# Three chunked mixers without the products of the zero first state and of the unread last one, and a last mLSTM chunk in another order

## The chip, the cores and the metric

The kernel runs on one core of a Trainium2 chip. Its time is the device time of one execution in microseconds (us). Engines: TensorE (PE; its weight loads PEld), VectorE (DVE), ScalarE (ACT), GpSimd (POOL) and SyncE (SP), which here only issues DMAs. Each engine works through its own list in order; they wait for each other by semaphores.

## What is computed

Three blocks in a row on x of 1024 positions by 1024 features, all float32: an S5 and a gated-MLP layer; a block of SSD and retention mixers with an MLP; and a block with an mLSTM, a convolution branch and a gated embedding. The change touches the three mixers that go through the sequence in 8 chunks of 128 positions and carry a state. Cut to what matters:

```python
# SSD: the state before chunk 0 is zero, the one after chunk 7 is dropped
def chunk_state_scan(states, decay):
    def step(carry, inp):
        s, d = inp
        return (carry * d + s).astype(carry.dtype), carry
    _, prev = lax.scan(step, jnp.zeros_like(states[0]), (states, decay))
    return prev
y = y_diag + y_off + x_c * d          # y_off: C @ prev * exp(a_cs)
# retention: the same scan; y = y_intra + y_inter, y_inter = q @ prev * decay
# mLSTM, per chunk, carry (C, n, m), zero at first, dropped at the end:
num = s @ v + inter * (q @ C);  den = sum(s) + inter * (q @ n)
C = decay * C + (w * k).T @ v;  n = decay * n + sum(w * k)
# third block, behind it
ya = ((norm(h) * g + skip * xc) * silu(za)) @ w_proj_a
yb = (silu(norm(conv31(ug))) * silu(zb)) @ w_pw2 + b_pw2
```

## The kernel before

**Products.** Each float32 matrix product is done as three with split operands: activations `Hhi`, `Hlo` (ScalarE writes the high part in `split_hi`, L585; VectorE the low part in `split_lo`, L592 or L594) and weights `w_hi`, `w_lo`. A weight tile of 128 output features is 48 matmuls of 128x512 (`pe_tile`, L445); it can be issued in four quarters ("parts"). SyncE loads raw weights (`load_tile`, L382) two slots ahead: it waits until the tile two before is split (`w_split`). GpSimd splits them (L412, L415) once the tile two before has been multiplied (`proj_done`); in the mLSTM stage ScalarE (L396) and VectorE (L402) do that instead. A finished tile is copied from PSUM by ScalarE and stored (`store_tile`, L473, L478). In the chunk loops all tiles use one PSUM buffer ("alone"), so each waits for the copy-out of the one before.

**Chunk loops.** TensorE fills the time between the steps of a chunk with quarter tiles of other projections. SSD (`ssd_pe`, `ssd_dve`, `ssd_act`, `ssd_sync`): per chunk 16 heads' products with the masked scores (L2096) and with the state (L2097), two update products (L2102), sums of squares (L2111); on VectorE the decays (L2011 to L2019), the skip term (L2022), the sum with y (L2026), the gate (L2029), the state (L2032, L2035). VectorE's L2022 releases the y products. Retention (`ret_pe`, `ret_dve`): L2192 scores times v, L2197 query times state, L2202 update; VectorE's L2267, L2270 for the state. mLSTM (`mlstm_pe`, `mlstm_dve`, `mlstm_act`): transposes of k and scores (L1455, L1459), y = L1470 (scores) and L1472 (state), parts 2 and 3 of tile gg 2c, four update pairs (L1483), each followed by one part of tile gg 2c+1, the transposes back (L1489), four parts of zb c. VectorE: bn statistics (L1562), square root on ScalarE (L1505), normalised y (L1581, L1583), state (L1590), addition and gate (L1600, L1602).

**The convolution.** The 31-tap convolution of the other branch runs on VectorE in 264 steps, most of them one L1113 operation of 128x1024, spread over the mLSTM loop in slots (`CONV_SLOTS`: 16 a chunk, the last step ends with the loop).

**Behind the mLSTM loop** (`convb_*`): TensorE sums the convolution over channels (L1641), VectorE makes a diagonal matrix of the mean (L1703), splits the eight mLSTM operands (`operand_dve`; the loads are `operand_load`, L606, the first four at once, each later one when the operand four before is split), TensorE multiplies tiles ya 0 to ya 7 with a spread of the diagonal (L1648) behind ya 0, VectorE and ScalarE centre and square the convolution (L1717, L1676, L1723) and TensorE sums the squares (L1659) inside ya 4. SyncE's order is that of `convb_sync`: the store of convolution tile 7, the weights of ya 0 and 1, operands 0 to 3, 4 to 7, convb (4 MB), half of zb (2 MB), the weights of ya 2 and 3, the other half of zb, the rest.

The engines' order in all this is written out by hand; there is no planner.

## Time and profile before

| | us |
|---|---|
| median of 3 runs | 3851.16 (3848.92 to 3854.87) |
| the profiled execution | 3850.53 |
| its span, first to last instruction | 3848.8 |
| TensorE busy | 3626.1 (94% of the span) |
| VectorE busy | 2126.0 (55%) |
| GpSimd busy | 1014.5 (26%) |
| ScalarE busy | 921.1 (24%) |

Mean granted TensorE clock: 0.972 of 2.4 GHz. The SSD loop runs from about 1221 to 1475 us of the span, retention to about 1743, the mLSTM loop from 3048 to 3418, and the stage behind it to 3545. Starts are us from the span's start; a TensorE matmul's end is modelled, so the start of the next is the better mark. A number in brackets behind a row is the idle time of that engine ahead of it and what ended it.

### The profile page before, as it was taken

The numbers are of one execution on the slowest core, as the hardware profiler recorded it, in microseconds if no ns is written. First come the engines' busy times: TensorE is split into PE (matmuls) and PEld (weight loads), VectorE is DVE, ScalarE is ACT, GpSimd is POOL, SyncE is SP. The second block draws the span as 40 slices with busy tenths as digits, with TensorE's granted clock in tenths as the row PEclk, the third lists the DMA queues.
The fourth block names the chain that finished last, engine by engine and source line by source line (L and its number), as shares of the span: only waits on it lengthen the run. The fifth ranks groups of instructions, "written<-read, shape, count | busy, mean of one in ns | idle before, by whom it ended". The sixth has DMA issues, their size and how long they took to land.

```text
span 3848.8 us, 44162 instructions
## 1 busy us (share of the span) xinstructions
PE 3626.1 (94%) x17330; PEld 2972.6 (77%) x17330; DVE 2126.0 (55%) x2140; ACT 921.1 (24%) x1022; POOL 1014.5 (26%) x457
## 2 busy tenths in 40 slices
PE   7888999999899999998999999998999999989997
PEld 4677878887787887777788888886778888867875
DVE  7588551265752664444421221245469888876646
ACT  3355221121122332311210000013331222224221
POOL 0000434333243222233344443433100000013432
PEclk9899999999899999999999999998999999999998
DMA  3234313352135655643111111113433555573421
GB/s 129 66 90 130 98 44 115 101 167 66 33 108 144 159 160 141 172 107 109 44 49 49 44 49 49 46 62 108 154 122 129 158 160 162 154 238 114 142 88 60
DMA packets 538866, 415.58 MB, mean 108 GB/s; under 512 B 33352, under 2 KB 496584, under 8 KB 538720
## 3 DMA queue, kind: packets, MB, share of 16 engines
q1 hardware_dynamic: 477168, 293.94, 27.8%
q10 hardware_dynamic: 61552, 119.65, 8.3%
q8 instruction: 97, 1.59, 0.2%
q14 instruction: 49, 0.40, 0.0%
HBM read 291.00 MB, written 120.16 MB: 107 GB/s over the span
## 4 chain that ended last, share of the span: by engine, by line
PE 83%; DVE 8%; ACT 3%; DVEq 3%; DMA 2%; issue 1%; SPq 1%; ACTq 0%; POOL 0%; POOLq 0%
PE proj_ps L445 72%; ACT stage L473 1%; DVE Hlo L592 1%; DVE Hlo L594 1%; PE mix_ps L696 1%; PE mix_ps L1472 1%; DVEq L552 1%; PE proj_ps L1483 1%; DVE AUX L675 1%; PE mix_ps L702 0%; PE proj_ps L2096 0%; PE mix_ps L658 0%; DVEq L673 0%; DVE AUX L540 0%; PE proj_ps L2097 0%
## 5 line engine op out<-in xcount | busy, mean ns | idle before, releaser
L445 PE MATMUL proj_ps<-Hhi,w_hi 128*128 128x512 f32 x4144 | 1330.2, 402 | 115.3 <-DVE Hlo L592 59.7
L445 PE MATMUL proj_ps<-Hlo,w_hi 128*128 128x512 f32 x4144 | 1292.4, 393 | 0.0
L445 PE MATMUL proj_ps<-Hhi,w_lo 128*128 128x512 f32 x4144 | 1287.6, 392 | 0.0
L412 POOL TENSOR_TENSOR w_hi<-w_raw,zero_col 128x1024 fp32r<-128x1024 f32 (+2 forms) x225 | 428.0, 1902 | 2751.4 <-PE proj_ps L445 1597.0
L445 PEld LDWEIGHTS proj_ps<-Hhi,w_hi 128*128 128x128 f32 x4144 | 774.1, 190 | 313.2 <-issue 82.7
L445 PEld LDWEIGHTS proj_ps<-Hlo,w_hi 128*128 128x128 f32 x4144 | 787.0, 190 | 168.8
L445 PEld LDWEIGHTS proj_ps<-Hhi,w_lo 128*128 128x128 f32 x4144 | 785.8, 190 | 168.8
L415 POOL TENSOR_TENSOR w_lo<-w_raw,w_hi 128x1024 fp32r<-128x1024 f32 (+2 forms) x225 | 584.4, 2597 | 32.0
L1113 DVE SCALAR_TENSOR_TENSOR WORK<-WORK,param_cols 128x1024 f32<-128x1024 f32 x240 | 308.3, 1285 | 20.2 <-issue 0.9
L473 ACT ACTIVATE stage<-proj_ps 128x1024 f32<-128x1024 f32 x112 | 130.2, 1163 | 600.9 <-PE proj_ps L445 599.9
L530 DVE TENSOR_TENSOR XT<-XT,proj_ps 128x1024 f32<-128x1024 f32 (+1 forms) x64 | 78.0, 1219 | 326.4 <-PE proj_ps L445 326.4
L2308 DVE TENSOR_TENSOR AUX<-proj_ps,AUX 128x1024 f32<-128x1024 f32 x22 | 26.9, 1225 | 208.2 <-PE proj_ps L445 208.2
L687 ACT ACTIVATE AUX<-XT 128x1024 f32<-128x1024 f32 (+1 forms) x48 | 51.0, 1061 | 338.0 <-DVE XT L530 311.3
L445 PE MATMUL proj_ps<-AUlo,w_hi 128*128 128x512 f32 x352 | 109.7, 393 | 0.0
L445 PE MATMUL proj_ps<-AUhi,w_hi 128*128 128x512 f32 x352 | 109.1, 391 | 0.0
L445 PE MATMUL proj_ps<-AUhi,w_lo 128*128 128x512 f32 x352 | 108.7, 390 | 0.0
L2297 ACT ACTIVATE AUX<-AUX 128x1024 f32<-128x1024 f32 x22 | 23.4, 1062 | 343.6 <-DVE AUX L2306 343.6
L486 DVE TENSOR_TENSOR stage<-proj_ps,AUX 128x1024 f32<-128x1024 f32 x24 | 29.4, 1224 | 137.1 <-PE proj_ps L445 135.0
L540 DVE TENSOR_TENSOR AUX<-AUX 128x1024 f32<-128x1024 f32 x32 | 80.7, 2523 | 33.0 <-ACT AUX L687 32.8
L592 DVE TENSOR_TENSOR Hlo<-WORK,Hhi 128x1024 fp32r<-128x1024 f32 x56 | 85.4, 1558 | 23.0 <-ACT Hhi L585 18.5
L402 DVE TENSOR_TENSOR w_lo<-w_raw,w_hi 128x1024 fp32r<-128x1024 f32 x64 | 78.1, 1222 | 19.8 <-ACT w_hi L396 16.5
L2306 DVE TENSOR_TENSOR AUX<-proj_ps,AUX 128x1024 f32<-128x1024 f32 x22 | 26.9, 1225 | 105.3 <-PE proj_ps L445 105.1
(420 smaller groups left out, 3439.7 us busy)
## 6 DMA issues: line engine op xcount, KB each, us to landing
w_raw<-in_w_in SPq DMA_DIRECT2D x101, 512.0 KB, 4.4
w_raw<-in_sgu_w_in SPq DMA_DIRECT2D x24, 512.0 KB, 3.7
w_raw<-in_w_out SPq DMA_DIRECT2D x24, 512.0 KB, 4.2
w_raw<-in_w_gate SPq DMA_DIRECT2D x22, 512.0 KB, 3.9
w_raw<-in_w_up SPq DMA_DIRECT2D x22, 512.0 KB, 3.8
w_raw<-in_s_w_in SPq DMA_DIRECT2D x16, 512.0 KB, 4.2
WORK<-mid_acs SPq DMA_DIRECT2D x8, 1024.0 KB, 16.4
mid_qkv<-stage ACTq DMA_DIRECT2D x16, 512.0 KB, 4.9
```

The costliest lines, as they stand in the source:

```text
L402: engine.tensor_tensor(wlo[slot][:, :, :], raw[slot][:, :, :], whi[slot][:, :, :].bitcast(F32), ALU.subtract)\
L412: nc.gpsimd.tensor_tensor(whi[slot][:, 0:kt, :], w, zero_col[:, 0:1].unsqueeze(2).to_broadcast([P, kt, P]), ALU.add)
L415: nc.gpsimd.tensor_tensor(wlo[slot][:, 0:kt, :], raw[slot][:, 0:kt, :], whi[slot][:, 0:kt, :].bitcast(F32), ALU.subtract).then_inc(w_split, 1)
L445: mm = nc.tensor.matmul(ps[:, h * HALF:(h + 1) * HALF], a[slot][:, k, :], b[:, at + k, h * HALF:(h + 1) * HALF], start=(k == 0 and n == 0) ...
L473: a = nc.scalar.activation(dst, src, func)
L530: nc.vector.tensor_tensor(x, x, o.unsqueeze(1), ALU.add).then_inc(psum_free, 1)
L540: nc.vector.tensor_tensor(nsq[0], nsq[0], nsq[1], ALU.add).then_inc(S("sq_added"), 1)
L552: dve.drain().then_inc(hf_ready, 1)
L592: m = nc.vector.tensor_tensor(dst, src, part.bitcast(F32), ALU.subtract)
L594: m = nc.vector.scalar_tensor_tensor(out=dst, in0=src, scalar=scale, in1=part.bitcast(F32), op0=ALU.mult, op1=ALU.subtract)
L687: nc.scalar.activation(nsq[1].unsqueeze(1), XT[:, ds(k, 1), :], ACT.Square).then_inc(S("sq_ready"), 1)
L1113: m = nc.vector.scalar_tensor_tensor(out=acc, in0=u[:, j:j + SEQ], scalar=col(f"convb_w{j}", k), in1=acc, op0=ALU.mult, op1=ALU.add)
```

## The change

In SSD, retention and mLSTM, chunk 0 leaves out the products with the state and writes the state by a copy; chunk 7 leaves out the update of the state; the memsets of the states go. In the last mLSTM chunk TensorE issues the transposes back behind part 4 and then parts 5 to 11; VectorE does 5 + 2 of its 16 convolution steps there and 9 behind the loop; ScalarE copies out tile gg 15 behind the store of the chunk. Behind the loop SyncE loads ya 2 ahead of the store of convolution tile 7, and ya 3 ahead of convb and zb; VectorE splits the operands ahead of the mean. The core of the diff:

```diff
-        CONV_GATES, CONV_FIRST, CONV_SLOTS = 6, 4 * STEPS + 4, (6, 1, 2, 2, 4, 1)
+        CONV_GATES, CONV_FIRST, CONV_SLOTS = 6, 4 * STEPS + 4, (6, 1, 2, 2, 4, 1, 5, 2)
+        LAST_SLOTS = 6
...
 def mlstm_pe(pe):
-                pe.wait_ge(S("ml_cx_ready"), 4 * c + 1)
                 for h in range(4):
                     o, vx = ml_y[:, h, 0:VW], hd(ml_vx)[:, h, :]
-                    nc.tensor.matmul(o, hd(ml_d)[:, h, :], vx, start=True, stop=False)
-                    for d in range(2):
+                    mm = nc.tensor.matmul(o, hd(ml_d)[:, h, :], vx, start=True, stop=(c == 0))
+                    for d in range(2 if c else 0):
                         mm = nc.tensor.matmul(o, k8(ml_qe)[:, 2 * h + d, :], cx(d, h), start=False, stop=(d == 1))
                 mm.then_inc(S("mx_y"), 1)
                 part(2)
                 part(3)
-                pe.wait_ge(S("ml_wk_ready"), c + 1)
-                for r in range(4):
+                if c == NCH - 1:
+                    part(4)
+                else:
+                    pe.wait_ge(S("ml_wk_ready"), c + 1)
+                for r in range(4 if c < NCH - 1 else 0):
...
-                for n in range(8, 12):
+                for n in range(8 if c < NCH - 1 else 5, 12):
                     part(n)
 def mlstm_act(act):
-                for s in range(2):
+                for s in range(2 if c < NCH - 1 else 1):
                     store_tile(act, "gg", c, s, ACT.Copy, alone=True)
...
                 act.dma_start(chunk_at("mlstm", c), k8(ml_o)).then_inc(S("mx_stored"), 16)
+            store_tile(act, "gg", NCH - 1, 1, ACT.Copy, alone=True)
             store_tile(act, "zb", 3, 1, ACT.Copy, alone=True)
 def mlstm_dve(dve):
-            nc.vector.memset(ml_cx, 0.0).then_inc(S("ml_cx_ready"), 1)
-                conv(0)
+                conv(0 if c < NCH - 1 else LAST_SLOTS)
...
                 tt(hd(ml_yn), hd(ml_yn), w.unsqueeze(2).to_broadcast([P, 4, ML_DH]), ALU.mult).then_inc(S("mx_yn"), 1)
-                for q in range(4):
+                if c == NCH - 1:
+                    conv(LAST_SLOTS + 1)
+                    tail_lo(dve, 24 + 3 * c + 2)
+                for q in range(4 if c < NCH - 1 else 0):
...
                 if c + 1 < NCH:
                     log_decay(c + 1)
-                conv(5)
+                    conv(5)
             conv_steps(dve, at[0], KT * STEPS)
 def convb_sync(sp):
             conv_store(sp, 6)
-            conv_store(sp, 7)
             for m in range(2):
                 load_tile(sp, "ya", 0, m)
             sp.wait_ge(S("mx_stored"), ML0["stored"] + 16 * NCH)
             operand_load(sp, "mlstm", mos, ks=range(OB))
+            load_tile(sp, "ya", 1, 0)
+            conv_store(sp, 7)
+            operand_load(sp, "mlstm", mos, ks=range(OB, KT))
+            load_tile(sp, "ya", 1, 1)
             sp.wait_ge(S("cb_stored"), 16 * KT)
             sp.wait_ge(S("cn_turned"), 1)
-            operand_load(sp, "mlstm", mos, ks=range(OB, KT))
             sp.dma_start(cn_c, tiles_of("convb")).then_inc(S("cn_in"), 16)
...
-            for m in range(2, 4):
-                load_tile(sp, "ya", m // 2, m % 2)
 def convb_dve(dve):
             dve.wait_ge(S("mx_stored"), ML0["stored"] + 16 * NCH)
+            operand_dve(dve, "mlstm", mos)
             dve.wait_ge(S("cn_turned"), 1)
...
-            operand_dve(dve, "mlstm", mos)
 def ssd_dve(dve):
-            nc.vector.memset(sd_prev, 0.0).then_inc(S("ssd_state"), 1)
...
-                nc.vector.tensor_copy(sd_cd, h16(ea)[:, :, CH - 1])
-                dve.drain()
-                nc.vector.tensor_tensor(g2(ea), g2(ea), x12[:, XBC_C:XBC_C + 2, :].unsqueeze(2).to_broadcast([P, 2, 8, P]), ALU.mult)
                 if c:
+                    nc.vector.tensor_copy(sd_cd, h16(ea)[:, :, CH - 1])
+                    dve.drain()
+                    nc.vector.tensor_tensor(g2(ea), g2(ea), x12[:, XBC_C:XBC_C + 2, :].unsqueeze(2).to_broadcast([P, 2, 8, P]), ALU.mult)
...
+                elif c == 0:
+                    dve.wait_ge(S("mx_update"), 1)
+                    nc.vector.tensor_copy(sd_prev, SD_UPD).then_inc(S("ssd_state"), 1)
 def ssd_pe(pe):
+                    mm = nc.tensor.matmul(o, sd_xdt[:, h * 64:(h + 1) * 64], h16(sd_s)[:, h, :], start=True, stop=(c == 0))
+                    if c:
+                        mm = nc.tensor.matmul(o, sd_prev[:, h * 64:(h + 1) * 64], h16(sd_bc[c % 2])[:, h, :], start=False, stop=True)
                 mm.then_inc(S("mx_y"), 1)
                 b(0)
+                if c < NCH - 1:
+                    pe.wait_ge(S("ssd_bt"), c + 1)
+                    for g in range(2):
+                        mm = nc.tensor.matmul(SD_UPD[:, g * HALF:(g + 1) * HALF], sd_bt[:, g * P:(g + 1) * P],
+                                              sd_xdd[:, g * HALF:(g + 1) * HALF], start=True, stop=True)
+                    mm.then_inc(S("mx_update"), 1)
 def ret_pe(pe):
-                for h in range(RET_HEADS):
+                for h in range(RET_HEADS if c else 0):
...
+                if c < NCH - 1:
+                    for h in range(RET_HEADS):
+                        j = h // 2
+                        mm = nc.tensor.matmul(RT_UPD[half(h), j * P:(j + 1) * P], rt_kd[:, h * 64:(h + 1) * 64],
+                                              rt_vt[:, h * P:(h + 1) * P], start=True, stop=True)
+                    mm.then_inc(S("mx_update"), 1)
```

The semaphores that the memsets had raised are counted one lower, and the updates of the mLSTM are counted from 2 * (NCH - 1).

## Rows read from the trace of the kernel before

**Rows 1.** The page: chain's shares by engine; the convolution's group (xcount, busy us, mean ns).
```profile
PE 83%; DVE 8%; ACT 3%; DVEq 3%; DMA 2%; issue 1%; SPq 1%; ACTq 0%; POOL 0%; POOLq 0%
...
L1113 DVE SCALAR_TENSOR_TENSOR WORK<-WORK,param_cols 128x1024 f32<-128x1024 f32 x240 | 308.3, 1285 | 20.2 <-issue 0.9
```

**Rows 2.** Timeline (start us, us, instruction, idle before and releaser), first SSD chunk.
```profile
1234.27 0.17 DVE L2017 COPY WORK<-WORK 128x16 f32<-128x16 f32 x1
...
1236.73 1.22 DVE L2022 TENSOR_TENSOR WORK<-WORK,param_cols 128x1024 f32<-128x1024 f32 x1
...
1238.09 0.70 PE L2096 MATMUL proj_ps<-WORK 128*64 128x128 f32 x4 [3.52 <-DVE WORK L2022]
...
1243.42 0.73 PE L445 MATMUL proj_ps<-Hhi,w_hi 128*128 128x512 f32 x2
```

**Rows 3.** Timeline, first mLSTM chunk.
```profile
3067.37 1.03 PE L1483 MATMUL proj_ps<-WORK 128*128 128x257 f32 x4
...
3067.64 1.00 ACT L473 ACTIVATE stage<-proj_ps 128x1024 f32<-128x1024 f32 x1
```

**Rows 4.** Timeline behind the mLSTM loop.
```profile
3418.30 1.84 PE L1641 MATMUL mix_ps<-ones,WORK 128*128 128x1 f32 x16
...
3422.84 2.00 ACT L585 ACTIVATE Hhi<-WORK 128x1024 fp32r<-128x1024 f32 x2 [3.31 <-DVEq L622]
...
3423.93 2.05 DVE L592 TENSOR_TENSOR Hlo<-WORK,Hhi 128x1024 fp32r<-128x1024 f32 x1 [1.24 <-ACT Hhi L585]
...
3426.12 1.19 PE L445 MATMUL proj_ps<-Hhi,w_hi 128*128 128x512 f32 x2 [5.98 <-DVE Hlo L592]
...
3456.86 1.89 POOL L412 TENSOR_TENSOR w_hi<-w_raw,zero_col 128x1024 fp32r<-128x1024 f32 x1 [31.96 <-DMA w_raw<-in_w_proj_a]
...
3462.13 1.19 PE L445 MATMUL proj_ps<-Hhi,w_hi 128*128 128x512 f32 x2 [9.03 <-issue]
```

**Rows 5.** Retention (timeline); windows: busy us by engine (PE first), PEclk, DMA share, GB/s.
```profile
1496.04 2.05 PE L2192 MATMUL mix_ps<-WORK 128*128 128x128 f32 x16 [1.33 <-DVE WORK L2265]
...
1238.00:1241.70 3.70, 3.61 (x36) 3.64 (x38) 0.00 (x0) 0.00 (x0) 0.00 (x0) 0.54 1.09 283
...
3462.10:3475.20 13.10, 13.07 (x47) 10.59 (x48) 3.75 (x2) 0.00 (x0) 5.95 (x2) 0.81 0.29 86
```

**Rows 6.** Chain of waits (start us, us, piece), first SSD chunk and last.
```profile
1242.17 0.23 PE proj_ps L2096 x4
...
1462.29 1.72 PE mix_ps L2102 x4
```

**Rows 7.** The load of the first gate tile in SSD (mid_z): issue and landing.
```profile
L1986 SPq DMA_DIRECT2D WORK<-mid_z x1: 359/359/359, 1236.2 to 1236.2; - x1
...
DMA to landing us min/median/max: 4.7/4.7/4.7
```

**Rows 8.** Chain of waits, first retention chunk and last.
```profile
1498.09 1.09 PE mix_ps L2197 x16
...
1723.12 1.02 PE mix_ps L2202 x16
```

**Rows 9.** Chain of waits, second mLSTM chunk (state products) and last (one update pair).
```profile
3103.68 0.87 PE mix_ps L1472 x4
...
3398.89 0.87 PE proj_ps L1483 x4
```

**Rows 10.** Timeline, last mLSTM chunk.
```profile
3392.23 0.73 PE L445 MATMUL proj_ps<-Hhi,w_hi 128*128 128x512 f32 x2 [0.24 <-ACT stage L473]
...
3406.01 1.03 PE L1489 MATMUL mix_ps<-ident_sb,WORK 128*128 128x128 f32 x8
3406.20 1.02 ACT L473 ACTIVATE stage<-proj_ps 128x1024 f32<-128x1024 f32 x1 [12.51 <-PE proj_ps L445]
...
3407.69 2.17 ACT L1513 ACTIVATE WORK<-mix_ps,param_cols 128x128 f32<-128x128 f32 x8 [0.46 <-ACT stage L473]
...
3412.59 0.38 ACTq L1521 DMA_DIRECT2D mid_mlstm<-WORK  x1
```

More of the change, by code:

```diff
@@ L1589, in mlstm_dve @@
                         x = ml_cx[:, (4 * d + h) * VW:(4 * d + h + 1) * VW]
-                        m = fma(out=x, in0=x, scalar=ml_bc[:, HALF + (h + 1) * CH - 1:HALF + (h + 1) * CH], in1=PP[0][:, j * HALF:j * HALF + VW],
-                                op0=ALU.mult, op1=ALU.add)
+                        if c == 0:
+                            m = nc.vector.tensor_copy(x, PP[0][:, j * HALF:j * HALF + VW])
+                        else:
+                            m = fma(out=x, in0=x, scalar=ml_bc[:, HALF + (h + 1) * CH - 1:HALF + (h + 1) * CH], in1=PP[0][:, j * HALF:j * HALF + VW],
+                                    op0=ALU.mult, op1=ALU.add)
                     m.then_inc(S("ml_cx_ready"), 1)
@@ L2191, in ret_pe @@
                     at = (h % 2) * HALF + h // 2 * P
-                    nc.tensor.matmul(RT_Y[:, at:at + P], rt_s[:, at:at + P], rt_vt[:, h * P:(h + 1) * P],
-                                     start=(h < 2), stop=False, skip_group_check=True)
-                for h in range(RET_HEADS):
+                    mm = nc.tensor.matmul(RT_Y[:, at:at + P], rt_s[:, at:at + P], rt_vt[:, h * P:(h + 1) * P],
+                                     start=(h < 2), stop=(c == 0 and h >= RET_HEADS - 2), skip_group_check=True)
+                for h in range(RET_HEADS if c else 0):
                     j = h // 2
@@ L2199, in ret_pe @@
                 mm.then_inc(S("mx_y"), 1)
-                for h in range(RET_HEADS):
-                    j = h // 2
-                    mm = nc.tensor.matmul(RT_UPD[half(h), j * P:(j + 1) * P], rt_kd[:, h * 64:(h + 1) * 64],
-                                          rt_vt[:, h * P:(h + 1) * P], start=True, stop=True)
-                mm.then_inc(S("mx_update"), 1)
+                if c < NCH - 1:
[4 more added lines that the diff above has]
+                    mm.then_inc(S("mx_update"), 1)
                 if c:
```

49 lines of the change are left out of this document (24 added, 25 removed).

## The prediction

> **What bounds the kernel now.** I read the page's chain of waits first. It gives 83% of the span to TensorE [rows 1], so work taken from another engine pays only where TensorE stands still for it. I then read the timeline around each first and last chunk and asked of each removed piece: is TensorE busy there without a break, or does it wait? In the SSD and retention loops the chunks after the first run without a break longer than a copy-out, so a TensorE piece removed there pays in full. In the first SSD chunk TensorE waits 3.52 us for VectorE [rows 2]. In the first mLSTM chunk it waits for ScalarE's copy-out, which waits for VectorE [rows 3]. Behind the mLSTM loop it waits twice: 5.98 us for the first split operand and 9.03 us with no releaser named, and that second wait ends when GpSimd, which had waited 31.96 us for a weight load, has split the weights of the third `ya` tile [rows 4].
>
> **First SSD chunk.** The copy L2017 (starts 1234.27) and the product L2019 stand ahead of L2022 (starts 1236.73), whose end releases the y products [rows 2]. Both go: L2022 starts 2.46 us earlier and so does TensorE. The y products run from 1238.09 to 1243.42, 5.33 us [rows 2]; 16 of the 32 go. The window over their start shows a clock of 0.54, which is the 1.2 GHz level for nearly all of it [rows 5]. The gap ahead of them shrinks from 3.52 to about 1.1 us, and behind a gap of 1.33 us in the retention loop [rows 5] sixteen matmuls of about the same size took 2.05 us, not double that; so I take the 2.4 GHz level: four records take 0.23 us [rows 6], 32 take 1.8 us, and 3.5 us go. If the clock stays low, 32 records at the window's rate (3.61 us for 36) take 3.2 us and only 2.1 go. Sum 6.0 us, bounds 4.6 and 6.0. What is late next is VectorE's product with the gate z, whose load is issued at 1236.2 and lands 4.7 us later, at 1240.9 [rows 7]. TensorE now asks for that product's square after y (1237.4), two quarter tiles and the update, about 1245; product (1.2 us, as L2022 [rows 2]) and square (about the same) take about 2.4 us from 1240.9, so z has some 1.5 us to spare. The copy in place of add and multiply of the state, and the missing memsets, are hidden: chunk 1 needs the state some 15 us later.
>
> **Last SSD chunk.** Its two update matmuls go: 1.72 us, between quarter tiles of one tile, so in full [rows 6]. **Retention.** First chunk: eight products with the zero state, 1.09 us, on the chain; last chunk: eight updates, 1.02 us [rows 8]. The VectorE operations that go (query decay, state update) run beside TensorE work and I count them at nothing; if one is on the path it would be worth up to 0.7 us more. Sum 2.1 us, bounds 1.6 and 2.8.
>
> **First mLSTM chunk.** Eight y products go; two of them (four records) take 0.87 us [rows 9], all 3.5 us. But the next tile cannot start before ScalarE's copy-out at 3067.64, and ScalarE takes that only after a square root which waits for VectorE's convolution steps and variance; VectorE does not wait for y here. L1483 starts at 3067.37 [rows 3]; it moves to 3063.9, and TensorE then stands from 3064.8 to 3068.7. Gain nothing, and a new gap of 3.9 us. The gap of 3.52 us was followed by a stretch at 0.54 of the clock lasting 3.7 us [rows 2, 5], in which 1.8 us are lost; TensorE is the bound from there on. I take a loss of 1.8 us; bounds: 0 (no fall, as after the 1.33 us gap) and 2.5.
>
> The Trainium skill ("TensorE: Matmul & The Clock Gate", section "HAM oscillation — how this bites in real kernels") says that waits in which the array is idle send the clock back to the low rate, so that the work behind them starts cold. It speaks against removing products in front of a fixed wait; by it the loss stands, without it the sum would be 1.8 us better.
>
> **Last mLSTM chunk.** Four update pairs go, 0.87 us each [rows 9]. The first filled the wait for the copy-out of tile gg 14, and TensorE starts the next tile at 3392.23 either way [rows 10]; it is worth nothing. The other three are worth 2.6 us. The transposes (0.87 us) now stand behind one quarter tile; where they stood they filled the wait of the next copy-out, so there 0.87 us more is exposed. The last loop tile (zb 7) starts and ends 1.7 us earlier: it ended at 3418.30 [rows 4], now 3416.6. The larger effect is on the other engines. The transposes began at 3406.01 and ScalarE's eight copies at 3407.69 [rows 10]; now they begin at about 3395.0 and 3396.3. The copies take 2.17 us, VectorE's addition and product with the hand-over 2.7 us (3409.86 to 3412.59), so the store of the chunk is issued at 3401.2, not 3412.59 [rows 10]. From that store to the first ScalarE split took 10.25 us (3412.59 to 3422.84) [rows 4, 10]: the operands would be there at 3411.5.
>
> What is late next is ScalarE, which must first copy out zb 7: it starts 0.2 us behind the tile's end, takes 1.02 us, and the next operation follows 0.47 us later [rows 10]; first split at 3418.3, and with 1.0 us for it and 2.05 us for VectorE's half [rows 4] the first operand is ready at 3421.4, against 3425.98. VectorE then has the old diagonal work behind the eight operands and TensorE may wait 0.2 us for it. **4.4 us** are gained up to the end of the first ya tile, 1.7 of them the shift above.
>
> VectorE pays for its early finish: nine convolution steps are now left behind the loop, 1.285 us each [rows 1] and about 1.36 with the gap between, 12.3 us from 3401.1 to 3413.4. GpSimd now splits the first ya tile in the middle of this. A two-input VectorE operation takes 1.22 us alone [rows 2] and took 2.05 beside GpSimd [rows 4]; with five steps affected the end is 3417. It decides only past 3418.3, when ScalarE is ready; if every step took 2.05 us it would be 3419.5 and cost 1.2 us.
>
> The Trainium skill ("SBUF — State Buffer", section "SBUF: two separate sides") says that VectorE operations with two SBUF inputs and GpSimd operations lock each other out for a whole instruction. By the rule a split of two GpSimd operations (some 4.3 us) moves the end of the steps by at most as much, to 3417.7, which is still hidden; the 2.05 us row agrees in direction.
>
> **Loads reordered.** The weights of ya 2 are now issued as soon as ya 0 is split (3409: GpSimd starts it when gg 15 is done, 3404), ahead of the two large loads (convb, zb) behind which they stood; GpSimd can split them once ya 0 is done (3436) and takes 4 to 5 us (its first half 1.89 us [rows 4]), by 3441; TensorE asks at 3448. The 9.03 us wait goes. With it goes the slow start: from 3462.1 a tile took 13.1 us at a clock of 0.81 [rows 5] where zb 7 took 11.0 (3407.3 to 3418.3) [rows 4, 10], **2.1 us**. The weights of ya 3 go behind operand 7 but ahead of the large loads: no wait. The convb tile load is issued some 5 us earlier than before, so the norm's chain moves with TensorE. Tail in all 4.4 + 9.0 + 2.1 = 15.5 us; bounds 4.4 (the stall stays) and 18 (no slow clock at the first ya tile either).
>
> **Sum.** 6.0 + 1.7 + 2.1 - 1.8 + 15.5 = 23.5 us. The profiled execution took 3850.5 us (span 3848.8); it becomes 3827.0. The median of the runs is 0.6 us above that execution, so 3827.6.
>
> **Rivals.** (a) The stall moves. The load of ya 4 now stands behind all 8 MB of convb and zb, of which the second half of zb waits for the last operand. A weight load in that place took until GpSimd's start at 3456.86 [rows 4]. TensorE asks for ya 4 at 3470 and GpSimd has to start by 3465, so there is room; if not, 9.0 + 2.1 us come back: 3838.7. Against it: the large loads start 5 us earlier. (b) The clock. The first SSD chunk stays low (-1.4), the new gap in mLSTM costs its upper bound (-0.7), and a new low stretch falls into the ya tiles (-2): 3831.7. For it: every shift changes what TensorE did before a rise or fall. (c) The removed loop products pay nothing, because other engines set the chunks: then only the tail stays, 15.5 - 1.8: 3836.8. Against it: the chain is TensorE throughout these loops. (d) The other side: the nine convolution steps. SyncE's store of the last convolution tile stands ahead of operands 4 to 7 and waits for them, and VectorE itself cannot split an operand before. They are hidden up to 17 us (3401.1 to 3418.3) and eat the whole gain at 41 us, 4.5 us a step; at 5 us a step the time is 3855. No row comes near: 2.05 us is the slowed operation, and GpSimd has one or two tiles to split meanwhile.
>
> **Chances.** Forecast 0.62 (its own range 3823 to 3832), (a) 0.15, (b) 0.13, (c) 0.07, (d) 0.03. Range 3819 to 3839: down to all upper bounds of the terms (0.7 + 1.8 + 2.5 us more) with some for the stages behind, up to (a). A change under 0.2% (7.7 us), about what a measurement of this kernel can tell from none, needs two rivals at once. Faster 0.95, same 0.03, slower 0.02.
>
> **What would show it.** Right: the y products of the first SSD chunk start about 1.1 us behind the last quarter tile and take 1.8 us; a gap near 3.9 us ahead of the second mLSTM tile with a clock below 1 behind it; the mlstm store of chunk 7 issued about 15 us ahead of zb 7's end; first Hlo ready about 5 us behind zb 7's end; no gap ahead of ya 2. Wrong: a wait ahead of ya 3 or ya 4, a TensorE wait for VectorE's L1113 operations ahead of the column sums, or low-clock stretches in new places.

## The result, and the profile after

| | before | after |
|---|---|---|
| median, us | 3851.61 (3848.14 to 3856.61, 7 runs) | 3840.04 (3835.91 to 3844.91, 7 runs) |
| ratio | | 0.9970, interval 0.9958 to 0.9981 |
| the profiled execution, us | 3850.53 | 3835.91 |
| its span, us | 3848.8 | 3834.2 |

The changed kernel is 11.6 us faster, about half of the 24 us forecast and 1 us above the top of the range. The profiled execution of after was the fastest of its seven. The shares by engine of the chain of waits are the same in both, so they cannot tell where the missing 12 us went:

```profile
PE 83%; DVE 8%; ACT 3%; DVEq 3%; DMA 2%; issue 1%; SPq 1%; ACTq 0%; POOL 0%; POOLq 0%
```

The timelines can. New lines of the code: in SSD L2108 are the y products (L2096 before), L2029 the product with the skip weights (L2022), L2074 the store of a chunk (L2063).

**SSD.** Timeline of after, first and second chunk:

```profile
1235.41 1.97 PE L2108 MATMUL proj_ps<-WORK 128*64 128x128 f32 x32 [1.07 <-DVE WORK L2029]
...
1240.66 2.63 SPq L1913 DMA_DIRECT2D WORK<-mid_acs  x1
...
1253.50 3.18 ACTq L2074 DMA_DIRECT2D mid_ssd<-WORK  x1
...
1266.07 2.92 DVE L2029 TENSOR_TENSOR WORK<-WORK,param_cols 128x1024 f32<-128x1024 f32 x1 [3.60 <-DMA mid_ssd<-WORK]
...
1269.14 0.70 PE L2108 MATMUL proj_ps<-WORK 128*64 128x128 f32 x4 [4.62 <-DVE WORK L2029]
```

The first row is the forecast to the digit: the y products start 1.07 us behind the quarter tile and take 1.97 us (against [rows 2]: 3.52 and 5.33). The last two rows give it back one chunk later. VectorE's skip product writes the buffer from which the store of chunk 0 is still reading, waits 3.60 us for it, runs 2.92 us beside GpSimd, and TensorE stands for 4.62 us. The store was issued 6.1 us earlier than before (1259.64 there) and landed no earlier. For that store alone, after and then before:

```profile
L2074 ACTq DMA_DIRECT2D mid_ssd<-WORK x1: 3177/3177/3177, 1253.5 to 1253.5; - x1
...
  DVE WORK L2029: 3.6, 1
...
DMA to landing us min/median/max: 12.5/12.5/12.5
```

```profile
L2063 ACTq DMA_DIRECT2D mid_ssd<-WORK x1: 447/447/447, 1259.6 to 1259.6; - x1
...
DMA to landing us min/median/max: 6.2/6.2/6.2
```

What it crawls beside is the load of the decay rows for chunk 2 (mid_acs), 1 MB, issued at 1240.66 and 19.5 us under way, so until 1260.2; before it went from 1243.52 to 1260.0.

**SSD to retention.** The last chunk is 1.8 us shorter (forecast 1.7). TensorE then waits for the first load of v. That load stands in SyncE's queue behind the loads of q and k (L2155), and they wait for SSD's last store. Before, then after (L2162 is v):

```profile
1489.38 2.55 PE L2173 MATMUL proj_ps<-WORK 128*128 128x128 f32 x16 [3.09 <-DMA WORK<-mid_qkv]
```

```profile
1479.72 0.38 SPq L2155 DMA_DIRECT2D WORK<-mid_qkv  x1
...
1483.21 0.43 SPq L2162 DMA_DIRECT2D WORK<-mid_qkv  x1
...
1489.32 3.75 PE L2187 MATMUL proj_ps<-WORK 128*128 128x128 f32 x16 [4.88 <-DMA WORK<-mid_qkv]
```

The wait is 1.8 us longer, and the sixteen products behind it take 3.75 us instead of 2.55. The chain of waits, in order of time, has the reason for the longer wait. Before, then after:

```profile
1475.47 4.33 DMA mid_ssd<-WORK
```

```profile
1473.61 6.09 DMA mid_ssd<-WORK
```

The last store was issued 1.9 us earlier and took 1.8 us longer, so it landed where it had landed before.

**First mLSTM chunk.** Timeline, and windows (busy us of PE, PEld, DVE, ACT, POOL, then PEclk, DMA share, GB/s), of after:

```profile
3067.37 0.30 ACT L1508 ACTIVATE WORK<-WORK,eps 128x4 f32<-128x4 f32 x1 [14.25 <-DVE WORK L1578]
3067.57 1.01 ACT L473 ACTIVATE stage<-proj_ps 128x1024 f32<-128x1024 f32 x1
...
3068.63 1.22 PE L445 MATMUL proj_ps<-Hhi,w_hi 128*128 128x512 f32 x2 [3.78 <-ACT stage L473]
```

```profile
3062.00:3068.00 6.00, 2.85 (x13) 2.07 (x11) 4.76 (x18) 0.63 (x2) 0.00 (x0) 0.94 1.21 291
3068.00:3074.00 6.00, 5.37 (x13) 4.21 (x14) 5.68 (x7) 1.64 (x2) 0.00 (x0) 0.50 0.28 103
```

As forecast: a wait of 3.78 us behind the square root and the copy-out of [rows 3], and the 1.2 GHz level behind it (PEclk 0.50).

**Behind the mLSTM loop.** Timeline and one window of after, against [rows 4, 5, 10]:

```profile
3403.26 0.38 ACTq L1524 DMA_DIRECT2D mid_mlstm<-WORK  x1
3403.31 14.25 DVE L1114 SCALAR_TENSOR_TENSOR WORK<-WORK,param_cols 128x1024 f32<-128x1024 f32 x8
...
3406.71 2.36 POOL L412 TENSOR_TENSOR w_hi<-w_raw,zero_col 128x1024 fp32r<-128x1024 f32 x1 [668.44 <-PE proj_ps L445]
3409.21 3.19 POOL L415 TENSOR_TENSOR w_lo<-w_raw,w_hi 128x1024 fp32r<-128x1024 f32 x1
...
3420.43 2.00 ACT L585 ACTIVATE Hhi<-WORK 128x1024 fp32r<-128x1024 f32 x2 [0.46 <-ACT stage L473]
...
3421.52 2.94 DVE L592 TENSOR_TENSOR Hlo<-WORK,Hhi 128x1024 fp32r<-128x1024 f32 x1 [2.64 <-ACT Hhi L585]
...
3424.60 1.19 PE L445 MATMUL proj_ps<-Hhi,w_hi 128*128 128x512 f32 x2 [3.72 <-DVE Hlo L592]
...
3438.04 1.89 POOL L412 TENSOR_TENSOR w_hi<-w_raw,zero_col 128x1024 fp32r<-128x1024 f32 x1 [14.67 <-PE proj_ps L445]
```

```profile
3450.60:3461.50 10.90, 10.90 (x49) 9.03 (x49) 10.62 (x7) 4.10 (x4) 5.22 (x2) 1.00 1.02 365
```

GpSimd splits ya 2 at 3438.04 (3456.86 before) and waited for TensorE, not for a load; the wait of 9.03 us is gone, and ya 2, in the window shown, takes 10.9 us at the 2.4 GHz level (1.00) where it took 13.1 us at 0.81.

### The profile page after: what moved, and what is told of

Its sections match the earlier page's. It is cut to its first block, busy times and chain, and to the rows that moved or that the text cites. A ratio compares the mean times of both kernels' runs of the same rounds, so it can differ in the third digit from the quotient of the medians.

```text
span 3834.2 us, 43926 instructions
## 1 busy us (share of the span) xinstructions
PE 3611.8 (94%) x17230; PEld 2961.1 (77%) x17230; DVE 2113.8 (55%) x2119; ACT 921.2 (24%) x1022; POOL 1017.8 (27%) x457
## 4 chain that ended last, share of the span: by engine, by line
PE 83%; DVE 8%; ACT 3%; DVEq 3%; DMA 2%; issue 1%; SPq 1%; ACTq 0%; POOL 0%; POOLq 0%
PE proj_ps L445 73%; ACT stage L473 1%; DVE Hlo L592 1%; DVE Hlo L594 1%; PE mix_ps L1472 1%; PE mix_ps L696 1%; DVEq L552 1%; DVE AUX L675 1%; DMA mid_ssd<-WORK 0%; PE proj_ps L1486 0%; PE mix_ps L702 0%; PE proj_ps L2108 0%; PE mix_ps L658 0%; DVEq L673 0%; DVE AUX L540 0%
```

## The experiments

All on chips with runs of the kernel before beside them, five rounds each. The median of before moves by up to 3 us between sets, so the ratios are the measure.

| kernel | median, us | ratio to before | interval |
|---|---|---|---|
| after_again | 3839.2 | 0.9961 | 0.9947 to 0.9975 |
| tail_only | 3836.9 | 0.9954 | 0.9940 to 0.9967 |
| loops_only | 3858.7 | 1.0006 | 0.9998 to 1.0015 |
| acs_later | 3841.3 | 0.9967 | 0.9955 to 0.9979 |
| w_early | 3840.8 | 0.9965 | 0.9951 to 0.9978 |
| acs2_act | 3843.1 | 0.9977 | 0.9967 to 0.9988 |
| y0_buffer | 3833.1 | 0.9949 | 0.9936 to 0.9963 |
| upd_kept | 3840.0 | 0.9975 | 0.9960 to 0.9990 |
| ret_early | 3832.2 | 0.9953 | 0.9940 to 0.9967 |
| ml0_kept | 3837.3 | 0.9959 | 0.9945 to 0.9972 |
| ml0_slots | 3829.8 | 0.9944 | 0.9929 to 0.9959 |
| loads_old | 3850.7 | 0.9993 | 0.9984 to 1.0002 |
| all3 | 3829.1 | 0.9932 | 0.9919 to 0.9946 |
| best | 3820.6 | 0.9919 | 0.9906 to 0.9933 |

A difference of 3 us is as large as these intervals, so each profile is also cut into stages at fixed marks of its timeline; in kernels that are alike in a stage the mLSTM column agrees to 1.2 us, SSD's to 2.0 us and the hand-over's (SSD 7 to retention) only to 2.7 us. Marks: VectorE's product that reads the turned x of an SSD chunk (L2006 before), its reduction in the first retention chunk (L2272), its product that reads the turned k of an mLSTM chunk, and the start of GpSimd's last weight split. Us between them:

| kernel | SSD chunk 0 to 1 | 0 to 2 | 0 to 3 | SSD 7 to retention | mLSTM 0 to 7 | mLSTM 7 to the last split |
|---|---|---|---|---|---|---|
| before | 30.6 | 61.5 | 92.3 | 56.1 | 320.5 | 420.3 |
| after | 24.7 | 61.6 | 92.4 | 57.4 | 322.9 | 403.4 |
| after_again | 24.7 | 61.4 | 92.2 | 57.3 | 322.9 | 406.8 |
| tail_only | 30.6 | 61.4 | 92.2 | 55.1 | 320.5 | 402.9 |
| loops_only | 24.7 | 62.1 | 93.0 | 55.7 | 323.0 | 420.9 |
| acs_later | 24.7 | 57.1 | 94.5 | 55.0 | 323.1 | 407.0 |
| w_early | 26.2 | 61.9 | 92.7 | 56.0 | 323.0 | 407.1 |
| acs2_act | 34.0 | 65.9 | 96.8 | 54.7 | 321.9 | 404.1 |
| y0_buffer | 24.7 | 55.6 | 86.4 | 56.8 | 322.9 | 407.2 |
| upd_kept | 24.7 | 63.0 | 93.9 | 56.7 | 323.0 | 403.4 |
| ret_early | 24.7 | 61.1 | 91.9 | 49.0 | 323.1 | 407.1 |
| ml0_kept | 24.8 | 61.3 | 92.2 | 54.9 | 320.4 | 402.8 |
| ml0_slots | 24.7 | 61.7 | 92.6 | 55.7 | 316.8 | 402.9 |
| loads_old | 24.7 | 61.7 | 92.6 | 55.9 | 322.7 | 420.5 |
| all3 | 33.6 | 65.5 | 96.3 | 49.0 | 316.8 | 409.8 |
| best | 24.7 | 55.6 | 86.4 | 49.0 | 316.8 | 403.1 |

**Which half earns the time.** Three kernels: the changed one once more, one with the changed tail and the old loops, and one with the changed loops and the old tail (the edit is the diff's, undone in one half).

> The changed kernel once more, so that its time beside the kernel before is known on this chip and a second profile shows which of the stage times are its own and which differ from one execution to the next. Both theories: a ratio of 0.9970, 3840 us, and the profiled execution anywhere between 3835.9 and 3844.9. Own theory (the loops give nothing, the tail gives everything): chunk 1 of the SSD loop again waits 4 to 5 us ahead of its y products and chunk 2 starts where it did before (1288.8, within 0.3 us); the retention loop starts within 0.5 us of the kernel before. Rival (these two were accidents of one execution, a DMA that landed late): chunk 2 starts 4 to 6 us earlier than in the kernel before in this execution.

> The loops as in the kernel before; only the last mLSTM chunk, the split work behind it and the order of the loads are changed. Own theory: the whole gain of the change is here, about 16 us (the profiles differ by 18.5 us in this stretch, of which some 2 us are given back in front of the norm of the convolution): 3835 to 3838 us, as fast as the whole change or up to 3 us faster, since the 2.3 us that the first mLSTM chunk costs are not paid. Rival (the forecast's sum, in which the loops carry 8 of 23.5 us): 15.5 us, but then the whole change has to be 8 us faster than this kernel.

> Only the products with the zero first state and the unread last updates are left out; the last mLSTM chunk keeps its place, but not its updates as before (they are computed), and the loads keep the old order. Own theory: same time as before, 3850 to 3854 us: 6.1 us won in SSD chunk 0 are given back in chunk 1, where VectorE waits for the store of chunk 0; 1.9 us of the last SSD chunk are given back at the hand-over to retention, 1 us of retention at the start of block 3; the first mLSTM chunk costs 2.3 us. Rival (forecast): 8 us faster, 3843.6 us.

The tail alone is as fast as the whole (0.9954 and 0.9961), the loops alone gain nothing (1.0006, at best 0.02% faster); the median of loops_only, 3858.7 us, lies above the 3850 to 3854 expected. The second profile of the same kernel repeats the loss in SSD to 0.2 us: 24.7 us to chunk 1, 61.4 to chunk 2. The forecast's loop terms are refuted, its tail is not.

**What holds SSD's second chunk: the order of loads.** Two reorderings within SyncE's queue and one across queues.

```diff
 # acs_later: ssd_sync, chunk 1
-                        sp.wait_ge(S("mx_y"), c)
-                        bc_load(sp, c + 1)
+                # behind the z and weight loads of chunk 1
+                if c == 1:
+                    sp.wait_ge(S("mx_stored"), 16)
+                    bc_load(sp, 2)
```

> The changed kernel, but in SSD chunk 1 the load of the decay rows for chunk 2 (mid_acs, 1 MB in packets of 512 B, issued at 1240.66 in the profile of after and landing 19.5 us later) waits for the landing of chunk 0's store and stands behind that chunk's weight loads. Own theory: the store of chunk 0 (issued at 1253.5, landing at about 1266.0) lands 3 to 4 us behind its issue, the wait of 3.60 us of VectorE ahead of the skip product and TensorE's 4.62 us are gone, and chunk 2 starts at 1282.7 and not at 1288.8; the 6 us then run on to the hand-over to retention, and of them 4 to 6 are left at the end: 3834 to 3836 us. Rival A (the store is late for another reason, the weight loads or the issue on ScalarE's queue): chunk 2 starts at 1288.8 and the time is 3840. Rival B (the loop is held by something that comes at a fixed time): chunk 2 starts 6 us earlier, but retention does not.

```profile
1262.50 1.22 DVE L2032 TENSOR_TENSOR WORK<-WORK,param_cols 128x1024 f32<-128x1024 f32 x1
...
1276.08 2.29 DVE L2008 TENSOR_TENSOR WORK<-WORK 128x2048 f32<-128x2048 f32 x1 [5.20 <-DMA WORK<-mid_acs]
...
1297.76 2.94 DVE L2032 TENSOR_TENSOR WORK<-WORK,param_cols 128x1024 f32<-128x1024 f32 x1 [3.53 <-DMA mid_ssd<-WORK]
```

These rows of VectorE's timeline show the skip product of chunk 1 at 1262.50 with no wait, as expected, and then the wait one chunk later, for the store of chunk 1. The store of chunk 0, issued at the same time as in after but with the decay rows out of its way, landed in a third of the time:

```profile
L2077 ACTq DMA_DIRECT2D mid_ssd<-WORK x1: 448/448/448, 1253.6 to 1253.6; - x1
...
DMA to landing us min/median/max: 4.2/4.2/4.2
```

The decay rows for chunk 2 now came late instead (5.20 us of VectorE ahead of L2008), and the store of chunk 1, issued inside them, took 11.7 us. The decay rows take at least 16.4 us in all eight chunks of this profile, so they may not start late either.

```diff
 # w_early: ssd_sync, chunk 0
+                    for m in (2, 3):
+                        load_tile(sp, "qkv", m // 2, m % 2)
                     wait_stored(sp, "z")
 # acs2_act: ssd_act, chunk 0 (and not in ssd_sync)
+                if c == 0:
+                    act.wait_ge(S("mx_y"), 1)
+                    bc_load(act, 2)
```

> The changed kernel, with the two weight loads of SSD chunk 0 (qkv tiles 2 and 3) issued ahead of SyncE's wait for the stored z instead of behind the load of z. The run before this one taught that the decay rows (mid_acs) take at least 16.4 us to land, so they must not start late, and that a store which falls into that time lands late. Own theory: SyncE's queue is free when the first y is done, the decay rows for chunk 2 are issued at 1237.5 instead of 1240.7 and, without two weight loads beside them, land by 1256 instead of 1260.2; the store of chunk 0 then lands by 1258, VectorE's skip product in chunk 1 starts at 1262.5 with no wait, chunk 2's product L2015 starts at 1284.4 (before 1290.6) and chunk 3's at 1315 (before 1321.4); 3834 us in the end, 6 less than the whole change. Rival A (the wait moves on by one chunk, as with the later decay rows): chunk 3 at 1321 to 1323, 3840 us. Rival B (GpSimd now splits tile 2 beside VectorE's products and slows them): y of chunk 0 starts 1 us later and half of the gain is left.

> The changed kernel, but the decay rows for SSD chunk 2 (mid_acs) are loaded through ScalarE's queue, right when the first y is done, and not through SyncE's. Two attempts to move loads within SyncE's queue left chunk 2 or 3 where it was. Own theory now: from the start of the SSD loop to about 1260 us SyncE's queue is never empty (two loads of decay rows of 16 us or more, xbc, z, weights and the third decay rows one behind the other), so the landing of the third decay rows at 1260, and the store of chunk 0 that crawls beside it, come at the same time whatever TensorE does. On the other queue the decay rows are issued at 1237.5 and move beside the rest: landed by 1256, the store of chunk 0 by 1259, no wait of VectorE at 1262.5, chunk 2's product at 1284.4 and chunk 3's at 1315, 6 us ahead; 3834 us. Rival (the sixteen DMA engines themselves, not the queue, are the limit): the decay rows land at 1258 or later, the wait stays at 3 us or moves to xbc or to chunk 2, and chunk 3 is at 1321.

Neither expectation came: w_early gained nothing, and acs2_act reaches chunk 3 4.3 us later than the changed kernel. SyncE's and TensorE's rows in w_early's and acs2_act's timelines, one fence each:

```profile
1241.35 0.37 SPq L1997 DMA_DIRECT2D WORK<-mid_z  x1
...
1270.36 2.43 DVE L2031 TENSOR_TENSOR WORK<-WORK,param_cols 128x1024 f32<-128x1024 f32 x1 [2.67 <-DMA mid_ssd<-WORK]
```

```profile
1236.27 0.38 ACTq L1913 DMA_DIRECT2D WORK<-mid_acs  x1
...
1258.49 1.94 PE L2090 MATMUL proj_ps<-ident_sb,WORK 128*128 128x128 f32 x8 [7.59 <-DMA WORK<-mid_xbc]
```

With the weights early the load of z came out late, 8.7 us behind the mark of chunk 0 (1232.69 in this profile), against 6.6 in after. With the decay rows on ScalarE's queue they were issued 4.4 us earlier and landed at 1257.3, 21.0 us later, and the load of xbc beside them took 21.8 us where it had taken 8.1: TensorE waited 7.59 us. A second queue brought no second road. The Trainium skill ("DMA: Bandwidth & Descriptors", section "Issuing engines are not separate DMA queues") says that DMAs from any issuing engine run on the same 16 DMA engines and interleave there; by that rule the second queue gives the decay rows no engines of their own, and the row agrees.

**What holds SSD's second chunk: the buffer.** The output of chunk 0 gets 1024 columns of its own, so nobody waits for its store.

```diff
+        sd_ys = [WORK[:, 16800:17824]] + [sd_y] * (NCH - 1)
...
-                    dve.wait_ge(S("mx_stored"), 16 * c)
+                    if c > 1:
+                        dve.wait_ge(S("mx_stored"), 16 * c)
```

> The changed kernel; the SSD output of chunk 0 lies in a buffer of its own, so that VectorE's skip product of chunk 1 waits for no store. Three reorderings of the loads left chunk 2's product 61.6 us (the changed kernel), 57.1 (and chunk 3 late by as much), 61.9 and 66.0 us behind chunk 0's. Own theory: the loads of these two chunks come just in time, only the store does not, since it is issued 12.8 us behind the decay rows and not 16.1; with no one waiting for it the skip product starts at 1262.5 and chunk 2's product comes 55.5 to 56 us behind chunk 0's, chunk 3's 30.8 us later: 3834 us, and the forecast's 6.0 us are paid. Rival (the DMA engines as a whole are what sets the loop up to chunk 2): something else comes late in its place, the decay rows or the weights of tile 4 (whose split GpSimd begins at 1266.0 in the changed kernel, at the landing), and the distance from chunk 0 to chunk 3 stays above 90 us: 3838 to 3840 us.

```profile
L2076 ACTq DMA_DIRECT2D mid_ssd<-WORK x1: 3125/3125/3125, 1257.0 to 1257.0; - x1
...
DMA to landing us min/median/max: 12.6/12.6/12.6
```

The store is as slow as before, 12.6 us, but has no one waiting. Chunk 2 comes 55.6 us behind chunk 0 and the distance to chunk 3 is 86.4 us, 6.0 less than in after. So the loads themselves came in time; what failed was one buffer, read by a store that now runs inside the load of the decay rows. With the 4.2 us of the same store in acs_later, this settles the cause of the largest miss.

**The hand-over to retention.** upd_kept computes the last SSD update again (`if c < NCH - 1:` around the two products becomes `if True:`; nobody reads them). ret_early takes the wait for SSD's last store out of the first loads' way:

```diff
 # ret_early: ret_sync
-            sp.wait_ge(S("mx_stored"), 16 * NCH)
-            wait_stored(sp, "qkv")
+            sp.wait_ge(S("mx_y"), NCH)
+            end = plan.ux["qkv"][7] + 1      # q and k: tiles 0 to 7
+            sp.wait_ge(stored[0], 16 + 16 * ((end + 1) // 2))
+            sp.wait_ge(stored[1], 16 + 16 * (end // 2))
...
+                if c == 0:
+                    wait_stored(sp, "qkv")
                 sp.dma_start(k8(rt_v), chunk_at("qkv", c, D)).then_inc(S("mx_side_in"), 16)
```

> The changed kernel, with TensorE's two update products of the last SSD chunk computed again (nobody reads them). For the hand-over to retention. Own theory: the 1.7 us were cover for the wait for SSD's last store and for the load of v behind it; with them back TensorE's wait ahead of L2187 is 3.1 us and not 4.9, and the retention loop starts within 0.4 us of where it starts in the changed kernel: 3840 us. Rival (the stores landed late by chance, and the 1.7 us would pay otherwise): retention starts 1.7 us later relative to SSD's chunk 7, 3842 us.

> The changed kernel, but the first loads of the retention loop do not wait for the landing of SSD's last store: q and k as soon as the last y is done and their tiles are stored, v behind the last stored qkv tile. Own theory: the 1.9 us which the last SSD chunk no longer spends on its update were given back because TensorE waits for v, whose load waits for the store; now v is issued at about 1476.5 instead of 1483.2 and lands by 1482, TensorE's wait of 4.88 us ahead of its L2187 goes or shrinks below 1 us, with it the low clock behind it; the retention loop starts 5 to 7 us earlier: 3834 us. Rival (VectorE's rotation, which still waits for the store, takes the place of v): TensorE waits at L2191 instead, for the rotation that ends at about 1484.5 to 1486, and 2 to 4 us are gained: 3837 us.

With the update the distance from SSD's chunk 7 to retention is 55.1 to 56.7 us (before, tail_only, upd_kept; mean 56.0); without it 54.7 to 57.4 us (ten profiles, mean 55.9), where the forecast had 2.8 us less (1.7 us less than upd_kept). In upd_kept the wait is 4.03 us, not the 3.1 expected, so that run does not settle the matter: with a spread of 2.7 us one profile cannot tell 1.7 us from nothing.

The sixteen profiles together say more. The last store takes 4.3 us in before and tail_only and 5.1 to 6.1 us in the fourteen others, upd_kept (5.2) among them. The DMA queues between its issue and its landing, before and then after:

```profile
q14 instruction: 1, 0.01, 0.4%
```

```profile
q8 instruction: 1, 0.02, 1.0%
q14 instruction: 1, 0.01, 0.3%
```

And a window of after, between the bulk of the store and its landing:

```profile
1477.50:1479.50 2.00, 2.00 (x10) 1.67 (x9) 0.00 (x0) 0.00 (x0) 0.00 (x0) 1.00 0.06 20
```

The fourteen have one packet of 16 KB of the instruction queue q8 inside the store, the two have none; in before that packet starts 9.8 us ahead of the store's issue, in after 1.7 us behind it. In after the DMA share is about 0.9 from 1474.0 to 1477.5 and then 0.06, a sixteenth, almost until the store lands. So the changed code seems to have moved a load of instructions into the store, and this cost what the missing update had gained. The two go together in all sixteen profiles; no run changes the packet alone.

ret_early goes beyond its expectation: 49.0 us. Its rows, from the timeline:

```profile
1476.95 0.38 SPq L2166 DMA_DIRECT2D WORK<-mid_qkv  x1
...
1478.29 1.23 DVE L2270 TENSOR_TENSOR WORK<-WORK 128x1024 f32<-128x1024 f32 x1 [9.14 <-DMA mid_ssd<-WORK]
...
1486.18 1.16 PE L2202 MATMUL proj_ps<-WORK 64*128 64x128 f32 x16 [0.68 <-ACT WORK L2242]
```

v is issued 4.8 us after TensorE starts the tile behind SSD (1472.11), against 9.9 us in after; VectorE's rotation starts at the store's landing, and TensorE's first wait is 0.68 us.

**The first mLSTM chunk.** ml0_kept is the changed kernel with the products of the zero state and their memset back. ml0_slots lets VectorE do less ahead of its statistics:

```diff
-                conv(0 if c < NCH - 1 else LAST_SLOTS)
+                conv(0 if c < NCH - 1 else LAST_SLOTS, -3 if c == 0 else 0)
...
-                    conv(5)
+                    conv(5, 1 if c in (1, 2, 3) else 0)
```

> The changed kernel, but the eight y products with the zero state are computed in the first mLSTM chunk (the memset is back too). Own theory: they filled TensorE's wait for the copy-out, nothing else; with them the gap of 3.78 us and the stretch at half clock behind it (3067.3 to 3074.1) are gone, and chunk 1 starts 2.3 us earlier (46.6 us behind the loop's start and not 48.8): 3837.7 us. Rival (the 2.3 us come from elsewhere in the chunk, VectorE's copies in place of the multiply-adds for instance): the distance stays 48.8 us.

> The changed kernel, but VectorE does three convolution steps instead of six ahead of its statistics in the first mLSTM chunk (the other three go one each to the ends of chunks 1 to 3). Own theory: the statistics start at 3060.0 and not at 3064.0, the copy-out behind the square root right after the tile's end at 3063.8, TensorE's gap shrinks from 3.8 to about 1.2 us and is followed by no low clock; the removed products now pay: chunk 1 starts about 4 us earlier than in the changed kernel, 3836 us. Rival (VectorE is the bound of this chunk: its work is only put off and it comes late with the rest): the gap moves to a later pair of updates or to chunk 1, and 0 to 2 us are left.

Putting useless work back makes the loop 2.5 us shorter (320.4 against 322.9), to 0.1 us the time before. Taking the wait away instead makes it 6.1 us shorter (316.8), about 2 us more than expected: the removed products then pay their 3.5 us and the low clock goes too. ScalarE and TensorE in ml0_slots:

```profile
3062.14 0.30 ACT L1508 ACTIVATE WORK<-WORK,eps 128x4 f32<-128x4 f32 x1 [10.17 <-DVE WORK L1578]
...
3062.86 1.02 ACT L473 ACTIVATE stage<-proj_ps 128x1024 f32<-128x1024 f32 x1 [0.43 <-PE proj_ps L445]
...
3063.94 0.73 PE L445 MATMUL proj_ps<-Hhi,w_hi 128*128 128x512 f32 x2 [0.24 <-ACT stage L473]
```

The copy-out now waits for TensorE (0.43 us) and not for VectorE. No run puts the three steps off with the products kept; in before TensorE waits only 0.29 us there. The rival, that VectorE would come late with the put-off steps, is refuted.

**The tail's two halves.** loads_old undoes the new order in `convb_sync` and `convb_dve` and keeps the early turn-back (the transposes back behind part 4).

> The changed kernel with SyncE's order of loads behind the mLSTM loop, and VectorE's diagonal ahead of the operands, as in the kernel before; the last chunk stays turned back early. Own theory: this splits the tail. The wait ahead of the third ya tile comes back: the large load of convb still stands ahead of that tile's weights and is issued once the operands are in, only some 1.5 us earlier than before; 9 us of wait and the slow clock behind it (2 us) return, and with them the slow stretch ahead of them: 3850 us, so the reordered loads are worth 11 to 14 of the 18.5 us. Rival (the early turn-back alone moves the large loads so far forward that the weights come in time): 3842 us. The first operand is split at 3424.6 in either.

SyncE, GpSimd and TensorE in its timeline:

```profile
3414.44 0.33 SPq L1142 DMA_DIRECT2D mid_convb<-WORK  x1
3414.82 1.52 SPq L382 DMA_DIRECT2D w_raw<-in_w_proj_a  x2
...
3458.78 2.59 POOL L412 TENSOR_TENSOR w_hi<-w_raw,zero_col 128x1024 fp32r<-128x1024 f32 x1 [27.43 <-DMA w_raw<-in_w_proj_a]
...
3464.75 1.19 PE L445 MATMUL proj_ps<-Hhi,w_hi 128*128 128x512 f32 x2 [9.38 <-issue]
```

3850.7 us against 3850 expected; the stage is 420.5 us long, as before. The early turn-back alone is worth nothing: SyncE issues the first weights and the operand loads only when the put-off convolution steps are done and tile 7 is stored (3414.44), and the 9 us wait stays. Nor does the forecast's split into 4.4 us for the one and 11.1 for the other hold: without the new order the 4.4 us are not there. That it is the new place of the store of tile 7 which lets the early turn-back count is read from these rows and has no run of its own, and no run has the new order of loads without the early turn-back, so what the loads are worth alone is not shown.

**Together.** all3 was ml0_slots, acs2_act and ret_early; best takes y0_buffer in acs2_act's place.

> The changed kernel with three repairs together: three convolution steps less ahead of the statistics in the first mLSTM chunk, the third decay rows through ScalarE's queue, and the early loads of retention. Own theory: 6 to 9 us (mLSTM, as run before) + 6 (SSD) + 5 to 7 (retention) below the changed kernel: 3820 us. Rival (what is won in SSD and retention is swallowed at the start of block 3, where TensorE waits for weights that come at a fixed distance from GpSimd's splits): only the mLSTM part stays, 3830 us.

> The changed kernel with the three repairs: three convolution steps less ahead of the statistics in the first mLSTM chunk, the early loads of retention, the own buffer for the output of SSD chunk 0. Own theory: below the changed kernel by 6 to 9 us (mLSTM), 7.5 us (retention, as run before) and 6 us (SSD): 3818 us, ratio 0.991. Rival (SSD's part is not there): 3823 us, ratio 0.9925.

all3 came at its rival's number (3829.1 against 3830) but not by its rival's mechanism: the retention part is there (49.0 us), and what is missing is SSD's (96.3 us, 10 more than in best). best, at 3820.6 us, lies between its expectation (3818) and the rival's 3823, but SSD's part is there; it is 0.81% faster than the kernel before and has the three short stages at once (86.4, 49.0 and 316.8 us); its interval lies below those of the changed kernel in both sets.

## Why the prediction was half right

- **First SSD chunk, 6.0 us forecast, 0 in the end.** In the chunk itself the step holds to 0.1 us (6.1). It failed in the sentence on what is late next: I asked what releases VectorE and TensorE in chunk 0 (z, the state) and not what releases them in chunk 1. "Sum 6.0 us" took for granted that a chunk's early end carries over. The wait for the store of chunk 0 stands in the code one line above the skip product, and the trace of before had its size: issued at 1259.64, landed 6.2 us later, needed at 1268.52, which left 2.7 us to spare where 6.1 were needed.
- **Last SSD chunk and first retention chunk, 2.8 us forecast, 0 measured.** "So in full" looked only at TensorE's tiles in front. Behind them TensorE waited 3.09 us for v, at the end of a chain that starts at the last store, and I did not read that row although it ends both stages. The store was issued earlier by what the update had taken, but took 6.09 us instead of 4.33, beside a packet of instructions, so v came no earlier and TensorE only waited longer (4.88 us). The products of the first retention chunk behind this wait ran slower (the sixteen of L2187 by 1.2 us), which ate the 1.1 us of the missing state products. The last retention update (1.0 us) cannot be told: the stretch behind it, up to mLSTM, differs by 8 us from profile to profile.
- **First mLSTM chunk, loss of 1.8 us forecast, 2.4 measured** (322.9 against 320.5), inside its bounds. Here I had asked what stands behind the removed work, and the same question would have settled the first item above.
- **Tail, 15.5 us forecast.** From mLSTM's chunk 7 to the last split the three profiles with the old loads have 420.3 to 420.9 us, the thirteen with the new ones 402.8 to 409.8 (mean 405.2): 15.4 us in the mean, 10.8 to 17.8 for single profiles, so that it comes this close to 15.5 is in part luck. The sum holds, its division does not: the early turn-back with the old order of loads is worth nothing, where the forecast had given it 4.4 us. The store of convolution tile 7 ahead of the operands, the likely reason, stands in the forecast only under rival (d). The first operand came 0.9 us later than forecast relative to zb 7, as VectorE's half took 2.94 us and not 2.05.
- **Rival (c)**, that the removed loop products pay nothing, was the case that came: it gave 3836.8 (by its own sum 3837.4, as the 0.6 us between the profiled execution and the median are left out) and 7%. The argument against it, that the chain is TensorE throughout, is the fault in short: the chain's shares are the same in both kernels, and the waits of 3 to 5 us that decided are about one per mille of it.
- **Rival (d)**: of the nine steps eight took 14.25 us, 1.78 each, and the ninth, the sum at 3417.66, 1.22; they ended at 3418.9, 1.5 us ahead of ScalarE's first split, and stayed hidden. **Rival (a)** did not come. **Rival (b)** came in part: the gap in mLSTM cost nearly its upper bound (2.4 of 2.5 us), and a new low-clock stretch came, though at the start of retention and not in the ya tiles (0.50, in the window of the last section). That was one of the three signs I had named for a wrong forecast; the wait ahead of the second SSD chunk's y, which cost the most, was not on the list.

Sum by the stages: 15.4 - 2.4 = 13.0 us, between the two comparisons of the kernels (11.6, and 14.8 in the second set). The tail's length comes in two groups, near 403 and near 407 us. The longer ones show one of two things. In after_again and ret_early TensorE waits 1.80 and 1.89 us for the last operands ahead of ya 1. In acs_later, w_early and y0_buffer, and in acs2_act (404.1 us), TensorE waits 0.2 to 0.7 us for VectorE's sum of squares in ya 4, and the granted clock of the next 8 us is 0.79 (all3: wait 1.93 us, clock 0.57, 409.8 us); in after there is no such wait and the clock is 1.00. But ml0_kept, ml0_slots and best have waits of 0.40 to 0.65 us there and keep 1.00, so what decides it stays open.

## What to carry over

When work is taken out of a loop's first or last step, follow the gain through the next wait of every engine, above all one for a store that frees a buffer: the two stores that decided here were issued 6.1 and 1.9 us earlier and landed no earlier, because other DMA traffic now fell beside them. Before removing work in front of a wait, move the wait; the products whose removal cost 2.4 us paid 3.7 us once VectorE's six steps had become three. When several loads compete, taking away the dependence (a second buffer for one chunk) worked where two reorderings and a second queue only moved the wait.

## What the runs showed of the hardware

- A load of 1 MB in rows of 512 B (the decay rows) takes 16.4 to 16.9 us in the median of its eight issues (before, after, acs_later), a weight load of 512 KB in the same loop 5.9 to 6.8. A store of 512 KB issued inside it took 12.5 us, against 6.2 at its end and 4.2 with the decay rows out of the way (acs_later). On another queue the load was no faster (21.0 us) and slowed the load beside it from 8.1 to 21.8 us.
- The same sixteen products behind a wait of TensorE (L2173 before): 2.02 us behind 2.73 us (tail_only), 2.55 behind 3.09, 3.75 behind 4.03 (upd_kept) and behind 4.88 (after). A window of after, then of tail_only, over their start, with PEclk 0.50 (the 1.2 GHz level) and 1.00:

```profile
1488.00:1491.00 3.00, 1.68 (x8) 1.71 (x9) 2.92 (x3) 0.00 (x0) 0.00 (x0) 0.50 1.13 337
```

```profile
1488.00:1491.00 3.00, 2.44 (x20) 2.28 (x20) 2.83 (x3) 0.38 (x1) 0.64 (x1) 1.00 1.23 304
```

So the wait that grew from 3.09 to 4.88 us made the products behind it 1.2 us slower. The Trainium skill ("TensorE: Matmul & The Clock Gate", section "HAM oscillation — how this bites in real kernels") says that idle waits bring the low rate back for the work that follows; the rows agree, and ml0_kept shows the reverse, cover that keeps the clock up.
- A store of 512 KB took 4.3 us in the two profiles without a 16 KB packet of the instruction queue inside it and 5.1 to 6.1 us in the fourteen with one (SSD's last store).
- Convolution steps of VectorE took 1.285 us alone [rows 1] and 1.78 on average beside 5.6 us of GpSimd's work (2.36 and 3.19, in the rows behind the mLSTM loop above). The Trainium skill ("SBUF — State Buffer", section "SBUF: two separate sides") has one of the two wait for the other's whole instruction; the trace agrees in direction: eight steps at 1.285 plus the gaps between are 10.9 us, 14.25 were measured, so an estimated 3.4 of GpSimd's 5.6 us fell on VectorE.
